# Reordering the early stages of an eight-core decoder layer: two scalings, two tile transposes and the masked mixing weights

### What does this kernel compute?

```python
h = rmsnorm(x, g_mix)
u, v, p, q, gate_logits = split(h @ w_in)
# A: chunked gMLP
u = gelu(u); vhat = layernorm(gelu(v), g_v, b_v)
w = where(causal, w_s, 0)                       # per group, 128x128
a = (u * (einsum('gij,bnjgd->bnigd', w, vhat) + b_s)) @ w_out_a
b = multiscale_pool(p) @ w_out_b                # B: trailing means
c = attend(q, mem_k, mem_v) @ w_out_c           # C: 256 memory tokens
x = x + (sig(g_a)*a + sig(g_b)*b + sig(g_c)*c) @ w_o
x = x + relu(rmsnorm(x) @ w_up)**2 @ w_down
y = rmsnorm(x, g_final)
```

### What was edited?

The VectorE instruction that scales tile 0 goes ahead of the one that makes tile 1's mean; the one that scales tile 4 goes ahead of tile 5's mean. Tiles 5 and 6 are transposed directly behind the v products of tiles 4 and 5, ahead of their gelu and statistics, and tile 5 is copied by VectorE and not ScalarE. The mixing weights are masked before tile 7's mean, and the v products of tile 6 stand before `setup_mm` and the first `MIX`.

```diff
-            def mm(i):
+            def mm(i, mid=None):
                 if i not in open_:
                     part(i, 0)
                 part(i, 1)
+                if mid is not None:
+                    mid()
                 bk, bk_b = open_[i]
...
         norm_b(*ns[0])
         gain_row(1)
         warm(4)
+        N(0)
         norm_b(*ns[1])
-        N(0)
         N(1)
...
-        for t in (4, 5):
-            norm_b(*norm_a([t]))
+        n4, n5 = norm_a([4]), norm_a([5])
+        norm_b(*n4)
         us = [U(0, 0, parts=(1,))]
         N(4)
+        norm_b(*n5)
         us.append(U(0, 1, parts=(1,)))
         T(4)
         norm_b(*norm_a([6]))
...
         n7 = norm_a([7])
         N(6)
+        setup_ops(0)
         norm_b(*n7)
         vmm, vfin, vout, vpart = V(BT[1])
-        vmm(0)
-        T(5, "act")
+        vmm(0, lambda: T(5))
         P(4)
         N(7)
-        vmm(1)
-        T(6)
+        vmm(1, lambda: T(6))
         P(5)
-        setup_ops(0)
         T(7)
         load_x(BT[2])
         load_next("kv")
-        setup_mm()
         nx = BT[2]
         na, nb = norm_new(2), norm_new(2)
+        vmm(2)
+        setup_mm()
         MIX(0, 0, *us[0], tmp=tM)
         norm_sq(na, 8)
-        vmm(2)
         MIX(0, 1, *us[1], tmp=tM)
```

### What does the profiler show before the change?

The page is one execution under the profiler, slowest core; times in us unless marked ns, Lnnn a source line. Parts: engine busy times, 40 slices in busy tenths (PEclk is TensorE's granted clock), DMA queues, the critical chain, the costliest instruction groups (busy, mean ns, idle before and its releaser), DMA issues.

```text
span 931.8 us, 15433 instructions; the slowest of 8 cores (926.5 to 931.8 us)
## 1 busy us (share of the span) xinstructions
PE 909.1 (98%) x5187; PEld 465.1 (50%) x5187; DVE 386.4 (41%) x642; ACT 306.1 (33%) x539; POOL 266.7 (29%) x286
## 2 busy tenths in 40 slices
PE   7989999999999999999999999999999999999996
PEld 3556555445555555544455444554445544455442
DVE  4577764233322222239522443224432244322675
ACT  4437756764222222223333001330013300133233
POOL 3244416233443333325333001330013300133112
PEclk9999999999999999999999999999999999999999
DMA  9874478022762221196620504005040050310233
GB/s 182 226 161 139 92 131 171 1 46 47 196 121 46 46 46 23 25 260 124 118 53 1 91 1 82 9 1 91 1 72 20 1 91 1 65 27 1 88 142 155
DMA packets 34778, 74.39 MB, mean 80 GB/s; under 512 B 19966, under 2 KB 20989, under 8 KB 31246
## 3 DMA queue, kind: packets, MB, share of 16 engines
q0 software_dynamic: 6480, 37.75, 23.7%
q1 hardware_dynamic: 27932, 35.37, 12.6%
q10 hardware_dynamic: 290, 0.30, 0.1%
HBM read 94.49 MB, written 10.22 MB: 112 GB/s over the span
## 4 chain that ended last, share of the span: by engine, by line
PE 95%; ACT 1%; DVE 1%; DMA 1%; issue 1%; POOLq 0%; POOL 0%; DVEq 0%; SPq 0%; ACTq 0%
PE bank L352 94%; PE bank L355 1%; DMA X<-x 1%; ACT L358 1%; DVE X L370 0%; ACT X L358 0%; DVE hT L370 0%; ACT CC L358 0%; ACT hT L374 0%; DVE hT L376 0%; DVE fA L370 0%; DVE stats L591 0%; DVE X L361 0%; DVE fW L361 0%; ACT fA L358 0%
## 5 line engine op out<-in xcount | busy, mean ns | idle before, releaser
L352 PE MATMUL bank<-hT,slot 128*128 128x436 bf16 (+3 forms) x2480 | 468.1, 348 | 1.7 <-ACT X L358 1.1
L352 PEld LDWEIGHTS bank<-hT,slot 128*128 128x128 bf16 x2480 | 239.5, 98 | 214.9 <-issue 6.1
L352 PE MATMUL bank<-slot,CR 128*128 128x512 bf16 (+1 forms) x1384 | 296.3, 377 | 0.0
L358 ACT ACTIVATE fA<-bank 128x436 f32<-128x436 f32 (+2 forms) x215 | 115.3, 544 | 332.5 <-PE bank L352 312.8
L352 PEld LDWEIGHTS bank<-slot,CR 128*128 128x128 bf16 x1384 | 135.4, 98 | 159.8
L370 DVE SCALAR_TENSOR_TENSOR X<-bank,stats,X 128x512 f32<-128x512 f32 (+1 forms) x137 | 102.3, 747 | 117.7 <-PE bank L352 117.6
L358 ACT ACTIVATE fW<-bank 128x436 f32<-128x436 f32 (+2 forms) x103 | 54.8, 534 | 167.0 <-PE bank L352 164.0
L361 POOL TENSOR_TENSOR CR<-fA 128x436 bf16<-128x436 f32 (+1 forms) x69 | 67.5, 980 | 107.1 <-ACT fA L358 103.1
L361 DVE TENSOR_TENSOR CR<-fA 128x436 bf16<-128x436 f32 (+1 forms) x51 | 32.8, 647 | 114.9 <-ACT fA L358 114.9
L361 DVE TENSOR_TENSOR fA<-bank,fA 128x436 f32<-128x436 f32 (+1 forms) x77 | 42.8, 605 | 81.8 <-PE bank L352 81.8
L159 POOL DMA_DIRECT2D slot<-wpk x33 | 18.6, 566 | 174.3 <-PE bank L352 168.4
(11 more groups left out here) (100 smaller groups left out, 474.7 us busy)
## 6 DMA issues: line engine op xcount, KB each, us to landing
slot<-wpk POOLq DMA_DIRECT2D x27, 1024.0 KB, 12.9
X<-x SPq DMA_DIRECT2D x30, 512.0 KB, 8.9
y<-hT SPq DMA_DIRECT2D x16, 512.0 KB, 2.7
slot<-wpk POOLq DMA_DIRECT2D x6, 512.0 KB, 13.1
X<-x POOLq DMA_DIRECT2D x4, 512.0 KB, 21.8
CR<-ck POOLq DMA_DIRECT2D x4, 512.0 KB, 9.7
CR<-cv POOLq DMA_DIRECT2D x4, 512.0 KB, 12.0
CR<-mem SPq DMA_DIRECT2D x2, 512.0 KB, 12.5
```

The lines of the kernel that those rows point to most:

```text
L352: s.op("pe", lambda e: e.matmul(out, lhsT=lhsT, rhs=rhs, start=start, stop=stop), R_, W_)
L358: s.op("act", lambda e: e.activation(out=out, in_=in_, func=func, **kw), R_, W_)
```

### How fast was the old version?

| | before |
|---|---|
| time, median of 3 | 931.56 us |
| profiled execution: its own time / span of its slowest core | 933.56 / 931.8 us |
| TensorE busy | 909.1 us (98%) |
| VectorE, ScalarE, GpSimd busy | 386.4, 306.1, 266.7 us |
| chain that ended last, TensorE's share | 95% |
| TensorE busy in 30 to 40, 40 to 50, 50 to 60, 60 to 70 us | 7.96, 9.31, 8.13, 10.00 us |
| granted clock in the same stretches | 1.00, 0.83, 0.83, 1.00 |

### What did the forecast say?

The prediction took TensorE to bound the kernel, losing time by waits and low clock. It summed 2.2 + 1.6 + 1.9 + 1.4 + 0.1 - 0.5 - 0.5 = 6.2 us to 925.4 us, forecast as 925.6 us, range 923.0 to 929.0.

### Faster or slower?

Change in run time: -0.29%.

The changed kernel takes 929.13 us (median of 10 runs, 928.67 to 931.62) against 932.33 us for the kernel before beside it (10 runs). The ratio is 0.9971, 95% interval 0.9960 to 0.9982: 2.7 us faster by the ratio. The medians of the two lie 3.2 us apart; the text goes by the ratio. The prediction's sum was 6.2 us (925.4 us, forecast as 925.6 us). 929.13 us lies just outside the range given.

What follows compares the result with a forecast made beforehand.

Steps and rivals of the forecast that it cites:

- 1.9 us of wait and 1.4 us of low clock: Before the setup matmuls: weights masked about 9 us sooner, v products in front, give 1.9 us and 1.4 us.
- Tile 4: 2.2 us of wait and 1.6 us of low clock: At tile 4's transposes: TensorE's 2.19 us idle goes, and the eight matmuls behind take 1.89 us, not 3.47 us.
- that gives 2.2 us and, if the clock holds, 1.6 us: Tile 4's scaling, moved ahead, ends near 37 us, before TensorE is free at 38 us: 2.2 us and 1.6 us.
- Nothing later being tied to a load: Behind the moved work: no later step waits for a load, so the summed 6.2 us reaches the end.
- Tile 0: a gain of 0.1 us: Tile 0's scaling starts about 1.4 us sooner, but tile 2's still waits for tile 3's sum: 0.1 us.
- the ways to the other side: Gaps moved, not closed, keep the clock low for some 16 matmuls each, 3 us apiece; VectorE's queue returns waits: 932.5 us.
- Its other gap, before tile 5's v products: Second of the moved gaps, besides that behind tile 1's transposes: clock low for some 16 matmuls, 3 us.
- VectorE's queue: 0.5 us at tile 5 and 0.5 us later: Tile 5's copy behind tile 6's scaling and masking: half a microsecond more idle; denser VectorE afterwards: another 0.5 us off.

### Why was the prediction right in direction and too large?

**The main cause of the gain** is the masking of the mixing weights, which VectorE starts 4 to 9 us sooner. Before, TensorE idled 1.87 us for it on all eight cores, and on six of them the granted clock then fell to half (1.2 GHz). With the masking moved alone the kernel took 0.9966 of the time before (3.2 us less), and the stretch from tile 7's transposes to the second window fell from 14.33 to 11.03 us, a mean over the cores. The prediction put 3.3 us on this term (1.9 us of wait and 1.4 us of low clock); that was right as a mean, though it is 2.1 us on the two cores without the low clock and 3.7 us on the six with it.

**Why only 2.7 us were left** when the predicted sum was 6.2 us: three terms were mis-sized. In the mean over the cores of the two profiled executions, tile 4 gave 1.5 us and not 3.8 us, tile 0 cost 1.0 us where it should have gained 0.1 us, and VectorE's queue cost 1.5 us and not 1.0 us: 6.2 - 2.3 - 1.1 - 0.5 leaves 2.3 us, which is the change of the mean span.

1. *Tile 4: 2.2 us of wait and 1.6 us of low clock.* Tile 4's scaling stood behind tile 5's mean, and the prediction counted as gain the whole of TensorE's wait for it and of the slow matmuls behind. Both numbers were read on the slowest core, and there they were true. On the eight cores the wait was 0.30 to 2.19 us, 1.3 us in the mean of the stretch, and the low clock followed it on one core alone, the one with the longest wait. Core 5 before, with the shortest:

```profile
38.97 0.61 PE L355 MATMUL bank<-bnd,X 128*128 128x128 bf16 x8 [0.30 <-DVE X L370]
39.41 1.89 PE L352 MATMUL bank<-hT,slot 128*128 128x512 bf16 x8
```

The step that failed is "that gives 2.2 us and, if the clock holds, 1.6 us", taken as a saving for every core. The slowest core can gain only until another is the slowest: its span fell by 4.9 us, that of the middle core (the median of the eight) by 2.1 us, and over many executions by 2.4 and 1.0 us (medians). Moved alone, tile 4's scaling gave 1.0 us (ratio 0.9989). "Nothing later being tied to a load" failed with it: tile 5's scaling stands behind tile 6's mean, which waits for tile 6 to land, and on five cores a wait of 0.32 to 1.52 us came up before tile 5.

2. *Tile 0: a gain of 0.1 us.* It was a loss. The earlier scaling of tile 0 brought the first transposes forward but not tile 2's, whose scaling still waited for tile 3's sum. TensorE stood idle for 0.6 to 1.4 us in between, and the first v products ran at 0.43 us a matmul for longer. The first pooling window, a fixed point behind the products of tiles 0 to 3, came 1.0 us later. With dummy matmuls in the gap the eight v products took 1.89 us on a core where they had taken 3.46 us. The prediction named this among the ways to the other side, at 3 us, but left it out of the sum. Its other gap, before tile 5's v products, came as named (1.39 to 1.69 us over the cores), but no core's clock fell behind it. The early tile 0 cost less at the end than at the start: with it put back, the window came 1.8 us sooner but the mean span fell by 0.8 us, since tile 6's load held tile 5 and tile 5's copy came later, and the time ratio stayed at 0.9971.

3. *VectorE's queue: 0.5 us at tile 5 and 0.5 us later.* The mechanism was right: tile 5's copy stood behind tile 6's scaling, the masking and tile 7's mean, and TensorE waited 1.39 us or more for it; from tile 5's to tile 6's transposes it took 0.88 us more than before. With the copy given back to ScalarE that stretch fell by 1.0 us and the ratio to 0.9960. Behind the second window 0.64 us were lost; 0.37 us or a little more of it is a wait of TensorE for VectorE, on the p rows of tile 7, within the second pooling window. Core 4 after:

```profile
61.12 1.04 PE L352 MATMUL bank<-bnd,CR 128*64 128x128 bf16 x40 [0.37 <-DVE CR L361]
```

This loss is in every kernel tried with the new order of the transposes and the v products, and in none without it; which of the two makes it was not separated.

What holds these together: with the masking and tile 4's scaling moved, and nothing else, the kernel took 0.9959 (3.8 us less), with a middle core 2.4 us under that of the whole change. So part of the expected gain was never on the other cores, and part was given back by the other four moves (tile 0's scaling, the order of the transposes, tile 5's copy, tile 6's v products).

**The clock.** The rows show two things. In the profile before, the granted clock of core 3 was 0.83 from 40 to 50 us and from 50 to 60 us, each time behind a wait of about 2 us, with matmuls of 0.43 us in place of 0.24 us; over the eight cores the wait of 1.87 us was followed by it six times. At the start, the matmuls also took 0.43 us, yet the granted clock's rows say 1.00 there, as on core 4 after, where the eight slow v products lie in this stretch:

```profile
14.00:20.00 6.00, 4.60 (x25) 2.42 (x25) 2.60 (x3) 2.62 (x3) 4.74 (x7) 1.00 1.03 160
```

That slow start is read from the durations alone. The Trainium skill, "TensorE: Matmul & The Clock Gate", section "Part 1: The HAM clock gate", says that the slow state is the default and that activity releases it, and gives 426.7 ns and 215.7 ns between starts of matmuls of 512 columns in the two states; this case agrees (3.62 us for eight slow ones on three cores of the changed kernel and 1.89 us for eight fast ones, each with the pipelined end of the last). The same page warns that how many matmuls are slow at the start varies from run to run; here the stretch from the first v product to tile 3's transposes varied from 1.72 to 2.68 us over the cores of the kernel before, and was 1.72 to 1.73 us on all eight once the gap was filled.

### What carries over to other kernels?

Read a wait on every core before it goes into a sum: the slowest core's rows hold its accidents, and the metric gains only down to the next core. On an in-order engine, ask of each instruction that is moved ahead what then stands in front of the next tile's, and when its data land: a saving ahead of a load that has not landed is kept only up to the landing. When work on the path is brought forward in part, look at the gap that it opens behind it: here eight cores of eight had a slow start with the gap and none with the gap filled, in one profiled execution each, though single cores of other kernels had such a gap and a quick start.

### What did the runs show of the hardware?

A wait of 1.87 us of TensorE was followed by a granted clock of half on six cores and not on two, in one execution of one program. The stretch from 48 to 57 us of the kernel before on cores 0 and 1 (columns as in the stretches above):

```profile
core 0: us, PE busy (x) PEld busy (x) DVE busy (x) ACT busy (x) POOL busy (x), PEclk, DMA share, GB/s
48.00:57.00 9.00, 7.20 (x56) 5.11 (x58) 6.86 (x13) 3.93 (x8) 3.71 (x5) 1.00 0.75 171
...
core 1: us, PE busy (x) PEld busy (x) DVE busy (x) ACT busy (x) POOL busy (x), PEclk, DMA share, GB/s
48.00:57.00 9.00, 7.13 (x51) 4.85 (x49) 5.07 (x9) 2.29 (x5) 2.41 (x3) 0.81 0.59 130
```

The wait itself is the same to the hundredth on both; the low clock cost about 1.7 us more (13.08 us on core 0 and 14.76 us on core 1 from tile 7's transposes to the second window, 11.03 us with the wait gone). In the kernel with tile 4's scaling moved alone, where the 1.87 us wait stayed, two cores of eight had the low clock. So a wait of the same length cost 2.1 us on one core and 3.7 us on another.

No row was found that sets them apart. The two cores spared in the kernel before had the shortest waits before tile 4 (0.47 and 0.30 us, the others 1.13 us or more), but in the kernel with tile 4's scaling moved alone no core waited there, and its two cores with the low clock had waited 0.80 and 0.32 us before tile 5 where one without it had waited 1.52 us. Nor does the length alone decide: in the two kernels in which the start was mended (tile 0 back, the gap filled) TensorE waited about 1.7 us before tile 5's v products on all sixteen cores, and no core's clock fell.

The low clock on some cores and not on others widens the distance between the slowest core and the middle one: 3.2 us before and 0.4 us after in the profiled executions, 1.9 and 0.5 us over many (medians).
